# First attention of a hybrid decoder layer: gate sums as extra rows of the score contraction, exps over two key tiles by 512 queries

### What is the reference?

```python
mod = jax.nn.silu(c) @ w_ada[l] + b_ada[l]          # six vectors of 1024 per batch element
h = rmsnorm(x, g_pre_mix[l]) * (1.0 + sc1) + sh1
fq, fk, fv, ff, mq, mk, mv, mi, mf, mo = jnp.split(h @ w_in[l], cuts, axis=-1)
fox_logf = jax.nn.log_sigmoid(ff + bg[:8])          # 8 heads of 64
...
F = jnp.cumsum(log_f, axis=-1)
s = q @ k^T * 64 ** -0.5                            # SEQ = 2048 queries and keys
s = s + F[:, :, q0:q1, None] - F[:, :, None, :q1]   # decay by the sums of the gates
s = jnp.where(mask, s, -jnp.inf)                    # causal
p = jax.nn.softmax(s, axis=-1)
out = p @ v[:, :, :q1]
```

### What does the change do?

- K of each head now has its own block of `KZ` (8 x 2048 columns), on the head's 64 partitions. In the other 64 partitions three rows of `QZ` hold minus the gate sums of the queries and meet three rows of ones in `KZ`, and three rows of `KZ` hold the gate sums of the keys and meet three rows of ones in `QZ`; the sums are split in three bf16 parts (`SPL`), transposed by TensorE, copied by ScalarE to `ROWS` and put in place by 16 DMAs. The exp needs no bias; `BIASF` and `MID` go.
- Query blocks are of 512; a group is two key tiles by up to 512 queries, 160 groups in all, in two slots of two banks. One exp does a group (1024, 896 or 384 columns). Scores run two groups ahead. Three output banks rotate; a reciprocal covers 512 columns.
- Modulation chunks 16 to 47 stay as columns of bank 7 and are read once, at the end. They come every third group.
- V lies as [V, ones, V] for two heads (`VA`, 768 columns a tile, not 1024), copied by one ScalarE instruction per tile; VectorE's V copies go. K copies are two of 64 partitions each. VectorE writes the ones of `VA`, GpSimd the fixed rows of `KZ` and `QZ`.

```diff
-            if s >= 2:
+            if 2 <= s < 16:
                 pe.wait_ge(s_mod, s - 1)
+            col = max(0, s - 16)
             for kc in range(8):
-                i = pe.matmul(PS[bank][:, 0:1], wt[:, kc * 128:(kc + 1) * 128], cs_bf[:, kc:kc + 1],
+                i = pe.matmul(PS[bank][:, col:col + 1], wt[:, kc * 128:(kc + 1) * 128], cs_bf[:, kc:kc + 1],
...
-                MID = sbt(ph, "MID", 128, F32)
-                BIASF = sbt(ph, "BIASF", 1024, F32)
-                QK = sbt(ph, "QKf", 4 * 2048, BF16)
+                R1 = GT[:, 0:128]
+                SPL = sbt(ph, "SPL", 384, BF16)
+                KZ = sbt(ph, "KZ", 8 * 2048, BF16)
                 QZ = AR
-                VA = sbt(ph, "VA", 16 * 1024, BF16)
-                WB = [VA[:, i * 1024:(i + 1) * 1024] for i in range(16)]
+                VA = sbt(ph, "VA", NVA, BF16)
+                WB = [KZ[:, i * 1024:(i + 1) * 1024] for i in range(16)]
...
-                LA = 3
-                items = [(h, qb, j) for h in range(8) for qb in range(8) for j in range(2 * qb + 2)]
-                G_CS, G_END = 21, 39
-
-                def mod_due(idx):
-                    return idx % 9 == 4 and idx // 9 < 32
+                G_CS, G_END = 20, 24
+
+
+                groups, blocks = [], []
+                for h in range(8):
+                    for qb in range(4):
+                        b = len(blocks)
+                        blocks.append((h, qb))
+                        for j in range(0, 4 * qb, 2):
+                            groups.append((h, b, [(j, 0, 512, 0), (j + 1, 512, 512, 0)]))
+                        groups.append((h, b, [(4 * qb, 0, 512, 0), (4 * qb + 1, 512, 384, 128)]))
+                        groups.append((h, b, [(4 * qb + 2, 0, 256, 256), (4 * qb + 3, 256, 128, 384)]))
+
+                def mod_due(g):
+                    return g % 3 == 1 and g // 3 < 32
+
+                def scores(g):
+                    return PSALL[:, (g % 2) * 1024:(g % 2) * 1024 + 1024]
+
+                def width(g):
+                    return sum(t[2] for t in groups[g][2])
+
+                def v_ones(h, j):
+
+                    o = j * 768 + (h // 2) * 192 + (h % 2) * 64
+                    return VA[:, o:o + 128]
+
+                ROWPS = PSALL[:, 2048:3072].bitcast(BF16)
...
+                PTA = sbt(ph, "ptf", 3 * 1024, BF16)
+                RD = [BCE[:, i * 512:(i + 1) * 512] for i in range(2)]
+                ROWS = PTA[:, 0:2048]
+                PT = [PTA[:, i * 1024:(i + 1) * 1024] for i in range(3)]
+                KZF = KZ[:].bitcast(F32)
+                QZF = QZ[:].bitcast(F32)
+
+                def heads4(t, p0, n, parity):
+                    return t[p0:p0 + n, :].rearrange("p (c l) -> p c l", l=2048)[:, :, parity * 1024:(parity + 1) * 1024]
+
+                def pool_fixed_rows():
+                    n = 0
+                    for parity in range(2):
+                        pa = 64 - parity * 64
+                        for t, p0, cnt, v in ((KZF, pa, 64, 0.0), (KZF, pa, 3, BF16_ONE_PAIR), (QZF, pa + 32, 3, BF16_ONE_PAIR)):
+                            if n:
+                                pool.wait_ge(s_kz, n)
+                            pool.memset(heads4(t, p0, cnt, parity), v).then_inc(s_kz, 1)
+                            n += 1
...
-                    for i in range(4):
-                        pool_ones(i)
-                    pool.wait_ge(s_vps, 4)
+                    pool.wait_ge(s_zero, 9)
+                    pool_fixed_rows()
+                    pool.wait_ge(s_va, 4)
...
+                    sp.wait_ge(s_kz, 6)
+                    sp.wait_ge(s_qz, 32)
+                    for h in range(8):
+                        pa = 64 - (h % 2) * 64
+                        if h == 0:
+                            sp.wait_ge(s_rows, 2)
+                        sp.dma_start(out=QZ[pa:pa + 3, h * 2048:(h + 1) * 2048], in_=ROWS[3 * h:3 * h + 3, :]).then_inc(s_aug, 16)
+                        sp.dma_start(out=KZ[pa + 32:pa + 35, h * 2048:(h + 1) * 2048],
+                                     in_=ROWS[32 + 3 * h:35 + 3 * h, :]).then_inc(s_aug, 16)
+                    sp.wait_ge(s_der2, 4)
...
+                            if blk == 3 and s == 7:
+                                pe_rows()
...
+                    pe.wait_ge(s_k, 32)
                     pe.wait_ge(s_qz, 32)
                     pe.wait_ge(s_va, 16)
-                    pe.wait_ge(s_vd, 16)
+                    pe.wait_ge(s_aug, 256)
+                    for g in range(2):
+                        pe_scores(g)
+                    for g in range(len(groups)):
+                        if g + 2 < len(groups):
+                            pe_scores(g + 2)
+                        pe_pv(g)
+                        if mod_due(g):
+                            pe_mod(16 + g // 3, 7)
+
+                def pe_rows():
                     pe.wait_ge(s_cb, 16)
...
+                    pe.wait_ge(s_g, G_END)
+                    pe.wait_ge(s_ln, 4)
+                    for tt in range(16):
+                        i = pe.matmul(ROWPS[0:24, tt * 128:(tt + 1) * 128], SPL[:, tt * 24:(tt + 1) * 24], ident_b,
+                                      is_transpose=True)
+                    i.then_inc(s_rowps, 1)
+
+                def pe_scores(g):
+                    h, b, tiles = groups[g]
+                    q_first = blocks[b][1] * 512
+                    if g >= 2:
+                        pe.wait_ge(s_exp, g - 1)
+                    for j, off, nq, q0 in tiles:
+                        diag = (j * 128 == q_first + q0)
+                        i = pe.matmul(scores(g)[:, off:off + nq], KZ[:, h * 2048 + j * 128: h * 2048 + (j + 1) * 128],
+                                      QZ[:, h * 2048 + q_first + q0: h * 2048 + q_first + q0 + nq],
+                                      start=True, stop=(not diag), skip_group_check=True)
+                        if diag and j >= 4 * blocks[b][1]:
+                            i = pe.matmul(scores(g)[:, off:off + 128], ident_b, trineg_b, start=False, stop=True,
+                                          skip_group_check=True)
+                    i.then_inc(s_s, 1)
+
+                def pe_pv(g):
+                    h, b, tiles = groups[g]
+                    pe.wait_ge(s_exp, g + 1)
+                    for j, off, nq, q0 in tiles:
+                        if j == 0 and b >= 3:
+                            pe.wait_ge(s_on, b - 2)
+                        last = (q0 == 384)
+                        i = pe.matmul(PS[4 + b % 3][:, q0:q0 + nq], v_ones(h, j), PT[g % 3][:, off:off + nq],
+                                      start=(j == 0), stop=last, skip_group_check=True)
+                        if last:
+                            i.then_inc(s_o, 1)
...
+                        if blk == 3:
+                            act.wait_ge(s_rowps, 1)
+                            act.activation(ROWS[0:24, :], ROWPS[0:24, :], AF.Copy, scale=-1.0).then_inc(s_rows, 1)
+                            act.activation(ROWS[32:56, :], ROWPS[0:24, :], AF.Copy).then_inc(s_rows, 1)
                         for tt in range(blk * 4, blk * 4 + 4):
                             act.wait_ge(s_vps, tt + 1)
-                            if tt == 0:
-                                act.wait_ge(s_ones, 4)
-                            act.activation(AP(VA, 16384, tt * 1024, [[256, 4], [1, 64]]),
-                                           AP(PSALL, 4096, (tt % 4) * 512, [[128, 4], [1, 64]]), AF.Copy).then_inc(s_va, 1)
-                    act.wait_ge(s_g, G_END)
-                    for idx in range(len(items)):
-                        h, qb, j = items[idx]
-                        nq = 128 if j == 2 * qb + 1 else 256
-                        bcol = j * 64 + qb * 8 + h
-                        act.wait_ge(s_s, idx + 1)
-                        act.activation(PT[idx % 4][:, 0:nq], PS[idx % 4][:, 0:nq], AF.Exp,
-                                       bias=BIASF[:, bcol:bcol + 1]).then_inc(s_exp, 1)
+                            act.activation(AP(VA, NVA, tt * 768, [[192, 4], [128, 2], [1, 64]]),
+                                           AP(PSALL, 4096, (tt % 4) * 512, [[128, 4], [64, 2], [1, 64]]), AF.Copy).then_inc(s_va, 1)
+                    for g in range(len(groups)):
+                        act.wait_ge(s_s, g + 1)
+                        act.activation(PT[g % 3][:, 0:width(g)], scores(g)[:, 0:width(g)], AF.Exp).then_inc(s_exp, 1)
...
+                    for hh in range(2):
+                        hk = 2 * ch + hh
+                        dve.tensor_copy(KZ[hh * 64:(hh + 1) * 64, hk * 2048 + blk * 512: hk * 2048 + (blk + 1) * 512],
+                                        PS[(12 * blk + 2 * ch) % 4][hh * 64:(hh + 1) * 64, :]).then_inc(s_k, 1)
...
+                    cs_f = AP(CS, 256, 0, [[16, 16], [1, 8]])
+                    r1 = R1.rearrange("p (t h) -> p t h", h=8)
```

(104 more changed lines are left out.)

3 lines of the change are left out of this document (removed).

### What did one profiled run look like?

How to read it: one execution, slowest core, us unless ns; L and a number is a source line. 1 busy time by engine, 2 the same in 40 slices (tenths; PEclk the granted TensorE clock), 3 DMA queues, 4 the chain that set the end, 5 groups by cost and what they waited for, 6 DMA issues and landing times.

```text
span 1137.4 us, 18231 instructions; the slowest of 8 cores (1129.4 to 1137.4 us)
## 1 busy us (share of the span) xinstructions
PE 995.4 (88%) x5733; PEld 499.5 (44%) x5733; DVE 691.2 (61%) x847; ACT 596.5 (52%) x1136; POOL 282.1 (25%) x278
## 2 busy tenths in 40 slices
PE   1659989997888897698768869999999999999997
PEld 1324455554555443443434424444444444444443
DVE  2434656665566386876859957777777777432222
ACT  1144369997899755644657755444444444221111
POOL 5100011110000045534711214444443433300000
PEclk9989998989889999998989879999999999999999
DMA  9963055559100051020457614444432221143331
GB/s 180 177 158 99 1 76 75 72 71 85 2 1 1 11 125 24 2 37 1 76 122 255 198 56 74 75 78 80 75 56 38 38 38 28 56 135 116 111 108 68
DMA packets 40089, 87.50 MB, mean 77 GB/s; under 512 B 7744, under 2 KB 8000, under 8 KB 39744
## 3 DMA queue, kind: packets, MB, share of 16 engines
q0 software_dynamic: 21456, 41.59, 24.4%
q1 hardware_dynamic: 18544, 44.75, 13.6%
HBM read 111.12 MB, written 16.79 MB: 112 GB/s over the span
## 4 chain that ended last, share of the span: by engine, by line
PE 75%; DVE 10%; issue 5%; DMA 5%; ACT 3%; POOL 2%; DVEq 0%; another core or an unknown queue 0%; ACTq 0%; POOLq 0%; SPq 0%
PE ps L1276 27%; PE ps L1352 13%; PE ps L371 9%; PE ps L356 6%; PE ps L758 5%; PE ps L297 4%; DMA sb_FW<-wfm 3%; DVE sb_rdf L564 3%; PE ps L1174 2%; PE ps L770 2%; DMA sb_OT<-xT 2%; PE ps L305 2%; DVE sb_Ym L1052 1%; PE ps L778 1%; DVE sb_h0C L1222 1%
## 5 line engine op out<-in xcount | busy, mean ns | idle before, releaser
L1276 PE MATMUL ps<-sb_BIGA,sb_AR 128*128 128x512 bf16 x1408 | 306.4, 381 | 0.0
L1309 DVE SCALAR_TENSOR_TENSOR sb_AR<-ps,sb_smalls,sb_AR 128x1024 f32<-128x1024 f32 (+2 forms) x176 | 225.7, 1283 | 85.8 <-ACT sb_AR L1285 76.6
L440 ACT ACTIVATE sb_ptf<-ps,sb_BIASF 128x256 bf16<-128x256 f32 x576 | 210.8, 534 | 24.9 <-PE ps L356 12.3
L1276 PEld LDWEIGHTS ps<-sb_BIGA,sb_AR 128*128 128x128 bf16 x1408 | 138.4, 98 | 167.6 <-issue 3.0
L1285 ACT ACTIVATE sb_AR<-ps,sb_smalls 128x1024 f32<-128x1024 f32 x88 | 106.0, 1205 | 159.5 <-PE ps L1276 159.5
L371 PE MATMUL ps<-sb_ptf,sb_VA 128*128 128x256 bf16 x576 | 161.2, 284 | 26.1 <-DVE sb_OT L567 18.2
L356 PE MATMUL ps<-sb_AR,sb_QKf 128*128 128x256 bf16 x576 | 159.2, 283 | 1.3 <-DVE sb_VA L466 1.3
L564 DVE RECIPROCAL sb_rdf<-ps 64x256 f32<-64x256 f32 x64 | 112.3, 1755 | 73.3 <-PE ps L371 72.6
L1352 PE MATMUL ps<-sb_wd,sb_G 128*128 128x512 bf16 x704 | 152.1, 379 | 0.0
L1263 POOL TENSOR_TENSOR sb_G<-sb_AR 128x2048 bf16<-128x2048 f32 x22 | 99.6, 4527 | 70.9 <-DVE sb_AR L1309 70.9
L1352 PEld LDWEIGHTS ps<-sb_wd,sb_G 128*128 128x128 bf16 x704 | 68.9, 98 | 83.1
(11 more groups left out here) (162 smaller groups left out, 1121.6 us busy)
## 6 DMA issues: line engine op xcount, KB each, us to landing
sb_AR<-wup POOLq DMA_DIRECT2D x44, 256.0 KB, 3.8
sb_OT<-xT SPq DMA_DIRECT2D x4, 2048.0 KB, 19.4
sb_wa<-wada POOLq DMA_DIRECT2D x32, 256.0 KB, 4.2
sb_xtC<-x SPq DMA_DIRECT2D x16, 512.0 KB, 4.8
x1s<-sb_x1C SPq DMA_DIRECT2D x16, 512.0 KB, 5.3
sb_BIGA<-x1s SPq DMA_DIRECT2D x16, 512.0 KB, 4.5
out<-sb_BIGA SPq DMA_DIRECT2D x16, 512.0 KB, 2.8
sb_FW<-wfm POOLq DMA_DIRECT2D x24, 256.0 KB, 7.9
```

The costliest lines, as they stand in the source:

```text
L440: act.activation(PT[idx % 4][:, 0:nq], PS[idx % 4][:, 0:nq], AF.Exp, bias=BIASF[:, bcol:bcol + 1]).then_inc(s_exp, 1)
L1276: ii = pe.matmul(PS[4 * (w % 2) + blk], W[w % 4][:, kc * 128:(kc + 1) * 128], hblk(kc, blk), start=(kc == 0), stop=(kc == 7))
L1309: dve.scalar_tensor_tensor(ACC[w % 3][:, lo:hi], PSALL[:, o + lo - sh: o + hi - sh], smalls[:, C_FCW + ch * 3 + tap: C_FCW + ch * 3 + tap ...
```

### How long did it take before?

| | |
|---|---|
| runs of the kernel | 1146.13, 1258.44, 1260.27 us |
| profiled execution, its own time | 1138.96 us |
| its span, slowest core (all cores) | 1137.4 us (1129.4 to 1137.4) |
| TensorE matmul (PE) busy | 995.4 us, 88%, 5733 instructions |
| VectorE (DVE) busy | 691.2 us, 61%, 847 |
| ScalarE (ACT) busy | 596.5 us, 52%, 1136 |
| GpSimd (POOL) busy | 282.1 us, 25%, 278 |

### What happened to the run time?

New time over old: 0.9453, so faster.

| | before | after |
|---|---|---|
| undisturbed runs, us | 1145.43, 1146.13 | 1083.04, 1083.09, 1084.06 |
| ratio after / before, 95% interval | | 0.9453 (0.9432 to 0.9475) |
| profiled execution, its own time | 1138.96 | 1084.06 |
| its span, slowest core (all cores) | 1137.4 (1129.4 to 1137.4) | 1082.5 (1075.4 to 1082.5) |
| first scores, mean of the cores | 153.8 | 169.2 |

The median over all runs of the kernel before, 1258.44 us, is a run in which the chip was in a slower state, as are 1172 and 1174 us after; they are left out on both sides.

What follows compares the result with a forecast made beforehand. The prediction took ScalarE to pace the attention loop of about 234 us; after the change, 150 us of TensorE work plus 15 of bubbles make 165, 69 less; with 4 more before it, 65 less gives 1077 us, range 1052 to 1106.

Steps and rivals of the forecast that it cites:

- The loop's length: Attention loop, first scores to the next stage's matmuls: forecast to fall from about 234 us to 165, 69 less.
- bubbles: In the loop: 15 us added because ScalarE and TensorE are nearly level and pass two score slots back and forth.
- What paid in it: ScalarE in the loop: same columns in 160 exps instead of 576, busy time from 210.8 us to 140.
- The two rows that the prediction named: Profile rows for ScalarE: a 1024-column activation takes 1023 ns, a 256-column exp 528.
- Output banks: In the loop: reciprocals double in width, halve in number, still 112 us; the third bank keeps them off the path.
- the 23 us of gaps before: Loop before, beyond ScalarE's 210.8 us: mostly at blocks' ends, TensorE waiting for an output bank behind a 1755 ns reciprocal.
- The start: Before the loop: ScalarE's row copies and sixteen small DMAs, awaited by the first scores, lengthen the path by about 4 us.
- The sum: Whole kernel: 65 us less than undisturbed executions of 1139 to 1146 us gives 1077 us.
- The other side: TensorE's clock at 1.2 GHz through the loop: 118 us become 235, nothing saved, 1165 us; chance of slower 0.03.

### Why the prediction came out as it did

**The main cause.** The change shortens the attention loop from 233.9 to 163.9 us (mean of the cores) and delays its start by 15.4 us; the time falls by about 63 us, from about 1146 to 1083 (by 55 between the two profiled executions). Most of the loop's 70 us comes from two things, each shown by a run of the kernel before with that alone changed. Leaving out the exp's bias operand, and with it the decay, made the loop 27.4 us shorter. A third output bank with the modulation products read once made it 22.0 us shorter. Both together: 47.5 us. The last 22.5 us come with blocks of 512 queries and exps over two key tiles. Going back to one exp per tile in the changed kernel made the loop 7.3 us longer, of which 1.9 us came in its first two thirds and 5.4 in the last, where stalls differ by some 3 us between runs of the same loop. So the exps' width is worth some 2 to 7 us, and the rest, which goes with the query blocks, was not taken apart.

**The loop's length, forecast 165 us after 234: right, and its terms near.** ScalarE was forecast busy for 140 us and was for 134.3. TensorE was forecast at 150 us of work and 15 of bubbles on top; in the profile of the slowest core it is busy for 145.5 us of 165, so the work was 4.5 us less and the gaps as much more. Of the gaps, 5.4 us are two stalls late in the loop that the prediction didn't have.

**What paid in it: only partly seen.** The prediction put ScalarE's saving down to fewer, wider exps. It took the pace of a 256-column exp with bias, 366 ns, added 0.83 ns for each further column, and so read all the rest as a fixed cost of any exp. Part of it was the bias operand that the change removes: the same 256 columns without bias take 390 ns and repeat every 301 ns instead of 366. With the bias dropped and nothing widened, ScalarE's exps fall from 210.8 to 168.7 us of busy time; the width takes them on to 134.3. So of the 76.5 us saved there, 42 were the bias's and 34 the width's. The two rows that the prediction named carried the sign: 528 ns for a 256-column exp with bias and 1023 for a 1024-column activation without are 0.64 ns per column apart, not 0.83. Without bias on either side the slope is 0.84 (486 ns for 384 columns, 1022 for 1024, in the changed kernel). The Trainium skill, ScalarE: Activation LUTs, What ACT_TABLE_LOAD costs, gives an activation 186 ns + 0.833 ns per column, about 93 ns more for each pointer operand, and an overlap of about 93 ns back to back. An estimate by it is 399 ns for 256 columns without bias, repeated every 306: the trace agrees (390, 301). For the bias it has 93 ns, where the pace here shows 65 and the mean duration 138; here the measurement decides.

**Output banks: right.** The prediction had the third bank keep the reciprocals, still 112 us in all (107.4 measured), off the path. With two banks in the changed kernel the loop grew by 15.5 us, and TensorE waited 14.5 us for VectorE's output product. It named such waits as most of the 23 us of gaps before, but gave them no term of their own.

**The start, "about 4 us": this is the step that failed.** The prediction gave the row copies and the small DMAs ahead of the first scores about 4 us. The scores came 15.4 us later in the mean of the cores and 17.6 on the slowest. The row copies and sixteen DMAs were named, but 4 us leave no room for sixteen issues in a row. One queue issues them mostly 0.68 us apart, the last 10.8 us after the first, and the scores start 4.8 us after that issue; TensorE stood 12.7 us. With the first scores waiting for their own head's two DMAs alone, TensorE stood 0.9 us there and the kernel took 1072.25 to 1074.80 us, about 10 us less. The other part was not in the prediction at all: GpSimd's memsets. Six of 3.5 to 3.6 us each came while VectorE wrote the products that feed the first projections, and about one product got through per memset: eight took 21.9 us, against 5.95 in the kernel before. The next block of x, for which TensorE waited 9.7 us before, hid most of that; 6 us of the slowest core's 17.6 were left at the last V projection. With the memsets held back behind the products, the last V projection ended within 1 us of the kernel before's, but the time stayed at about 1083 (1080.60 to 1085.09), since the loop came out 3 us longer. All of that lies in its last third, where TensorE stalls for 2 to 6 us at a time; why is open.

**The sum.** 69 us less in the loop and 4 more ahead of it gave 65 less and 1077 us. It was 70 less and 15 more in the profile. The timed runs show about 63 us less, the two profiled executions 55, and 1083 to 1084 us lies inside the forecast range of 1052 to 1106: the forecast of the whole is better than its start term, partly because the two runs of before that it starts from differ by 7 us (1139 and 1146).

**The other side.** The strongest case against a gain was that denser matmuls pull TensorE's granted clock down to its lower level through the loop. It rose: 0.94 over the loop after, 0.91 before.

### What carries over to other kernels?

Price an activation by its operands as well as by its columns: a per-partition bias in 576 short exps cost 27 us of a 234 us loop, and a few extra rows of the contraction carry the same sum at no cost inside the loop where the partitions are free. Putting the rows in place is not free: here TensorE stood 12.7 us for it. Count small DMAs on one queue as a chain, issue by issue (0.68 us each here), and let the first consumer wait only for its own. Before GpSimd gets a long memset, look at what VectorE does in that stretch: short pieces, or another time, keep it from standing.

### What did the runs show of the hardware?

- A GpSimd memset keeps VectorE's SBUF-to-SBUF product (float32 in, bfloat16 out) waiting until it ends: products came 3.7 us apart under memsets of 3.6 us and 1.17 us apart under four memsets of 4.46 us together. Three partitions cost as long as 64 (3.61 us). VectorE's casts out of PSUM weren't held up: in the run with the memsets held back, K casts fell beside them and took 0.7 us. The Trainium skill, SBUF — State Buffer, SBUF: two separate sides, says that GpSimd and a VectorE operation in a two-port mode share a port pair under an exclusive lock, held for the whole instruction; the trace agrees (the products ended 0.3 us behind each memset).
- After the idle 12.7 us TensorE began at its lower level, 1.2 GHz (0.50 granted in the first 4 us, 0.80 in the next), and the first 512-column matmul took 0.58 us. After a wait of 0.9 us it began at 2.4 GHz (1.00), with 0.38 us.

```profile
171.00:175.00 4.00, 3.29 (x13) 1.58 (x14) 0.00 (x0) 1.83 (x3) 0.00 (x0) 0.50 0.00 0
175.00:179.00 4.00, 3.93 (x28) 2.02 (x28) 2.60 (x1) 2.86 (x5) 0.54 (x1) 0.80 0.23 21
```

These are windows of the changed kernel's loop start (us; busy us of PE, PEld, DVE, ACT, POOL; granted clock, DMA share, GB/s): 0.50 and 0.80 are the granted clock.

- Up to the DMAs by which SyncE writes four modulation vectors to DRAM in pieces of 4 bytes, the cores of the changed kernel agree within 0.7 us (110.4 to 111.1 us of loop); behind them they differ by 6 (49.1 to 55.3). There TensorE stalls on six of the eight cores for 2.4 to 3.9 us at a time. In the kernel before with its exps' bias left out, four cores have a stall of 4.1 to 7.7 us there and loops of 207.7 to 211.8 us; the other four have none and loops of 201.8 to 204.7 us. Whether the DMAs cause it is not shown.
